# A routed mixture-of-experts loop on one core: the order of two pieces of TensorE's work in each step

## The chip, the cores and the metric

The kernel runs on one core of a Trainium2 chip. The metric is the device time of one execution in microseconds (us). The names used here: PE is TensorE, ACT is ScalarE, DVE is VectorE, POOL is GpSimd, SP is SyncE, which issues most of the DMAs.

## The reference, cut to what matters

One layer of a model with 1152 tokens of 1024 features (1024 latent tokens, 128 context tokens). Its first half is a mixer, which the change leaves alone. The second half sends each token through one shared expert and through 8 of 64 routed experts:

```
scores = sigmoid(x @ w_router); 8 experts per token, limited to 4 groups
w = scores of the chosen, divided by their sum, x 2.5
sort the 1152 * 8 assignments by expert, pad each expert to blocks of 128 rows
for each block (xb, e):
    y = (silu(xb @ w_gate[e]) * (xb @ w_up[e])) @ w_down[e]     # 1024 -> 256 -> 1024
routed = sum over a token's assignments of w * y
out = layer_norm(ALPHA * x + g2 * (routed + shared))
```

All in float32. Weights of one expert: gate and up 1 MB each, down 1 MB.

## The kernel before, in words

Each engine has a program of its own, written out by hand; semaphores order them. Nothing is planned by a tool: on each engine the instructions run in the order in which the code issues them.

Float32 products are made from parts: each operand is split into a high part (a rounded copy, made by ACT) and a low part (the rest, made by DVE or POOL), and `products` makes three matmuls for each chunk of 128 (high with high, high with low, low with high).

Blocks of 128 rows are numbered b. Blocks 0 to 8 are the shared expert's (`NT` = 9), blocks 9 and up are the routed ones, j = b - 9. There are 104 routed blocks in this data, and 64 experts, so some blocks bring a new expert and the others go on with the one before. `routed_steps` is a loop over j, which every engine runs; p = b mod 2 picks one of two buffers.

PE in step b (L942 to L950):
- `gate_up(b)`: 24 matmuls of block b with gate and up into PSUM bank 2 + p. It waits for `xT_ready` (the block turned and split) and `gu_low` (its weights split).
- `turn_h(b-1)`: 2 transposes of the hidden rows of block b-1 into bank 6.
- `turn_x(b+2)`: 8 transposes of the gathered rows of block b+2 into banks 0 and 1. It waits for the gather (`xg_in`) and for `xT_ready` of block b+1, which frees the banks.
- `down(b-2)`: 12 matmuls with the down weights into banks 4 and 5. It waits for `hT_ready`, for `y_ready` of block b-3 (the banks are read) and for `d_low`.

ACT in step b (L809 to L818): `silu(b)` (L768); `h_high(b-1)` (L745); `x_high(b+2)` (L740), which waits for turn_x(b+2); if block b+2 has a new expert, `gate_up_high`, two copies (L681), which waits for `gu_landed`; `routed_out(b-2)` (L762), which reads banks 4 and 5 behind down(b-2), waits also until the scatter of block b-4 has landed and raises `y_ready`; if block b has a new expert, `down_high` (L686).

DVE in step b (L1231 to L1238): `gate(b)` (L1193), `h_low(b-1)` (L1188), `x_low(b+2)` (L1183), `next_gather` (L1199), `gate_up_low` for a new expert (L1027, two pieces), `next_scatter` (L1204).

POOL in step b (L657 to L664): `gather(b+4)` (L632), which waits for turn_x(b+2) and `next_gather`; `down_low` for a new expert (L619); `scatter(b-2)` (L650), which adds the block's result to the accumulator in DRAM.

SP runs a loop of its own over the experts (L558 to L568): it waits until gate and up of the one have landed and tells ACT (`publish_gu`, L517), waits for `gu_low` and loads gate and up of the next into the freed half, waits for `d_low` and loads the next down (L493), and tells ACT of the down that has landed (L521). There are two buffers for raw weights and two for split ones.

Of the kernel before, what the change touches and what calls it, by code (L numbers as in the profile page):

```python
# [124 lines left out]
def build(nc, A, out_prompt, out_sample, out_state, stage=9, dbg=None):  # L125

    ctx = ExitStack()
    with ctx:
# [320 lines left out]
        def is_block(b, n):  # L449
            return isinstance(b, int) and b == n  # L450

        def at_least(eng, s, value):

            if not isinstance(value, int) or value > 0:
                eng.wait_ge(s, value)
# [373 lines left out]
        def phase3_pe(pe, project):  # L829
# [50 lines left out]
            def products(dst, lhs, rhs, chunks):  # L880

                terms = [(j, a, b) for j in range(chunks) for a, b in ((0, 0), (0, 1), (1, 0))]
                for t, (j, a, b) in enumerate(terms):
                    last = mm(dst, lhs(a, j), rhs(b, j), start=(t == 0), stop=(t == len(terms) - 1))  # L884
                return last
# [10 lines left out]
            def expert(j):  # L896
                if isinstance(j, int) and j < 0:
                    return 0, 0
                x = expert_of(pe, j)
                return x, pe.snap(x % 2)  # L900

            def gate_up(b, p, j):

                x, q = expert(j)
                pe.wait_ge(xT_ready, b + 1)
                pe.wait_ge(gu_low, x + 1)
                w = [gu_split(q, s).rearrange("p (t c n) -> p t c n", t=2, c=KD) for s in range(2)]
                products(ps[:, 2 + p, :].rearrange("p (t n) -> p t n", t=2),
                         lambda s, c: xT[:, p, s, c * P:(c + 1) * P], lambda s, c: w[s][:, :, c, :], KD).then_inc(gu_mm, 1)

            def turn_h(b, p):

                pe.wait_ge(h_ready, b + 1)
                at_least(pe, hT_ready, b)
                for c in range(2):
                    last = pe.transpose(ps[:, 6, c * P:(c + 1) * P], h_sb[:, p, c * P:(c + 1) * P], ident)  # L916
                last.then_inc(ht_mm, 1)

            def down(b, p, j):

                x, q = expert(j)
                pe.wait_ge(hT_ready, b + 1)
                at_least(pe, y_ready, b)
                pe.wait_ge(d_low, x + 1)
                v = [d_split(q, s).rearrange("p (c n) -> p c n", c=2) for s in range(2)]
                for h in range(2):
                    last = products(ps[:, 4 + h, :], lambda s, c: hTe[:, p, s, c * P:(c + 1) * P],
                                    lambda s, c: v[s][:, c, h * 512:(h + 1) * 512], 2)
                last.then_inc(y_mm, 1)

            def turn_x(b, p, j):

                if isinstance(b, int) and b < NT:
                    pe.wait_ge(rows_in[p], 16 * (b // 2 + 1))
                else:
                    pe.wait_ge(xg_in[p], 8 * (j - (p + 1) % 2) + 16)
                at_least(pe, xT_ready, b)
                for c in range(KD):
                    last = pe.transpose(ps[:, c // 4, (c % 4) * P:(c % 4 + 1) * P], xg[:, p, c * P:(c + 1) * P], ident)  # L939
                last.then_inc(x_t, 1)  # L940

            def step(b, p, j):  # L942
                gate_up(b, p, j)
                turn_h(b - 1, 1 - p)
                if is_block(j, 0):
                    down(b - 2, p, j - 2)
                    turn_x(b + 2, p, j + 2)
                else:
                    turn_x(b + 2, p, j + 2)
                    down(b - 2, p, j - 2)  # L950

            pe.wait_ge(y3_used, NT)
            turn_x(0, 0, -NT)
# [2 lines left out]
            for b in range(NT):  # L956
                p = b % 2
# [40 lines left out]
                if b == 6:  # L998
                    pe.wait_ge(nb_ready, 2)
                    mm(ps[:, 7, 0:1], cmp_b[:, 0:P], skip, start=True, stop=True)  # L1000
                    mm(ps[0:NBP - P, 7, 1:2], cmp_b[:, P:NBP], skip, start=True, stop=True)
                    mm(ps[0:1, 7, 4 * E:4 * E + NBP], ones[0:E, :], cmp_b, start=True, stop=True).then_inc(rank_mm, 1)
            last = routed_steps(pe, step)
            turn_h(NT + last + 1, (NT + 1) % 2)
            for u in range(2):
# [1251 lines left out]
```

## Time and profile before

| | us |
|---|---|
| median of 3 runs | 1798.75 |
| lowest and highest of them | 1797.79, 1806.94 |
| the profiled execution | 1792.3 |
| its span, first to last instruction | 1790.7 |
| PE busy | 1687.4 |
| DVE busy | 936.6 |
| ACT busy | 847.4 |
| POOL busy | 778.4 |

The profile is of one execution, and the rows below come from it. A row of the timeline says that an instruction group began at so many us from the span's start. The mixer takes the time up to about 600 us, the routed blocks run from about 700 to 1700 us, and then the final normalization follows.

### The profile page before, as it was taken

The numbers are of one execution on the slowest core, as the hardware profiler recorded it, in microseconds if no ns is written. First come the engines' busy times: TensorE is split into PE (matmuls) and PEld (weight loads), VectorE is DVE, ScalarE is ACT, GpSimd is POOL, SyncE is SP. The second block draws the span as 40 slices with busy tenths as digits, with TensorE's granted clock in tenths as the row PEclk, the third lists the DMA queues.
The fourth block names the chain that finished last, engine by engine and source line by source line (L and its number), as shares of the span: only waits on it lengthen the run. The fifth ranks groups of instructions, "written<-read, shape, count | busy, mean of one in ns | idle before, by whom it ended". The sixth has DMA issues, their size and how long they took to land.

```text
span 1790.7 us, 32687 instructions
## 1 busy us (share of the span) xinstructions
PE 1687.4 (94%) x8612; PEld 1317.1 (74%) x8613; DVE 936.6 (52%) x1466; ACT 847.4 (47%) x950; POOL 778.4 (43%) x445
## 2 busy tenths in 40 slices
PE   6999999999899899999999999999999999999944
PEld 2677778888455588888888787888888877878821
DVE  7532311158478885445546455454644655555528
ACT  2321012262032443556667667575656666767622
POOL 2230000300003555547556656676557566766620
PEclk9999999999999899999999999999999999999968
DMA  8515531020652374677979898898888888988776
GB/s 350 179 50 176 177 118 39 24 98 24 235 188 95 98 233 154 235 207 250 328 237 306 274 304 273 271 311 271 285 252 260 284 272 282 294 295 275 224 245 260
DMA packets 102448, 390.78 MB, mean 218 GB/s; under 512 B 21667, under 2 KB 38304, under 8 KB 74624
## 3 DMA queue, kind: packets, MB, share of 16 engines
q1 hardware_dynamic: 62576, 289.25, 43.7%
q0 software_dynamic: 37232, 91.44, 20.2%
q10 hardware_dynamic: 2592, 9.44, 1.9%
q8 instruction: 32, 0.52, 0.1%
q14 instruction: 16, 0.13, 0.0%
HBM read 339.94 MB, written 84.72 MB: 237 GB/s over the span
## 4 chain that ended last, share of the span: by engine, by line
PE 71%; DVE 9%; DMA 9%; issue 4%; ACT 3%; POOL 2%; ACTq 1%; SPq 1%; DVEq 0%; POOLq 0%
PE ps L884 38%; PE ps L2069 12%; DMA arena<-hx_dram,arena 6%; PE ps L939 5%; PE ps L2210 4%; PE ps L1992 2%; DMA acc_dram<-arena 2%; POOL d_split L619 1%; PE ps L916 1%; PE ps L2200 1%; PE ps L2042 1%; PE ps L2104 1%; DVE arena L1334 1%; PE ps L2165 1%; DVE small L1643 1%
## 5 line engine op out<-in xcount | busy, mean ns | idle before, releaser
L884 PE MATMUL ps<-gu_split,xT 128*128 (+1 forms) x2712 | 636.1, 390 | 0.1
L884 PEld LDWEIGHTS ps<-gu_split,xT 128*128 128x128 f32 x2712 | 508.5, 188 | 108.2 <-issue 3.0
L619 POOL TENSOR_TENSOR d_split<-raw,d_split (+1 forms) x65 | 299.4, 4607 | 153.2 <-ACT d_split L686 152.8
L884 PE MATMUL ps<-d_split,hTe 128*128 (+1 forms) x1356 | 341.3, 401 | 14.6 <-ACT arena L762 12.4
L1027 DVE TENSOR_TENSOR gu_split<-raw,gu_split (+1 forms) x130 | 293.3, 2298 | 97.8 <-ACT gu_split L681 97.8
L884 PEld LDWEIGHTS ps<-d_split,hTe 128*128 128x128 f32 x1356 | 249.3, 190 | 65.7 <-issue 18.9
L681 ACT ACTIVATE gu_split<-raw (+1 forms) x130 | 241.9, 1909 | 27.3 <-SPq L517 18.3
L650 POOL DMA_INDIRECT acc_dram<-arena x104 | 177.2, 1704 | 130.0 <-DVE arena L1204 100.0
L632 POOL DMA_INDIRECT arena<-hx_dram,arena x108 | 148.3, 1373 | 132.8 <-DVE arena L1199 102.6
L1193 DVE TENSOR_TENSOR arena<-ps,arena 128x256 f32<-128x256 f32 x113 | 70.4, 623 | 257.4 <-ACT arena L768 257.0
L1183 DVE TENSOR_TENSOR xT<-ps,xT 128x1024 fp32r<-128x1024 f32 x115 | 140.7, 1224 | 99.9 <-ACT xT L740 99.8
L2069 PE MATMUL ps<-hT_split,w_split 128*128 128x512 f32 (+1 forms) x816 | 189.9, 390 | 0.0
L2069 PEld LDWEIGHTS ps<-hT_split,w_split 128*128 128x128 f32 x816 | 150.2, 188 | 37.1 <-issue 7.1
L762 ACT ACTIVATE arena<-ps,arena 128x1024 f32<-128x1024 f32 x104 | 114.9, 1105 | 111.3 <-DMA acc_dram<-arena 65.0
L740 ACT ACTIVATE xT<-ps 128x1024 fp32r<-128x1024 f32 x115 | 118.2, 1028 | 64.6 <-PE ps L939 64.6
L613 POOL DMA_INDIRECT list_dram<-arena x72 | 80.5, 1119 | 141.2 <-DVE arena L1104 120.2
L768 ACT ACTIVATE arena<-ps 128x256 f32<-128x256 f32 x113 | 43.3, 383 | 200.0 <-PE ps L884 197.4
L939 PE MATMUL ps<-const,arena 128*128 128x128 f32 x920 | 121.7, 276 | 15.6 <-DVE arena L1134 7.7
L2210 PE MATMUL ps<-arena 128*128 128x512 f32 x288 | 128.6, 601 | 3.5 <-DVE arena L1134 2.9
L686 ACT ACTIVATE d_split<-raw (+1 forms) x65 | 124.1, 1909 | 13.5 <-SPq L521 9.6
L939 PEld LDWEIGHTS ps<-const,arena 128*128 128x128 f32 x920 | 104.7, 142 | 19.0 <-issue 10.9
L2210 PEld LDWEIGHTS ps<-arena 128*128 128x128 f32 x288 | 54.1, 192 | 66.9 <-issue 62.3
(317 smaller groups left out, 1435.9 us busy)
## 6 DMA issues: line engine op xcount, KB each, us to landing
raw<-w_exp_gate SPq DMA_DIRECT2D x64, 1024.0 KB
raw<-w_exp_up SPq DMA_DIRECT2D x64, 1024.0 KB
raw<-w_exp_down SPq DMA_DIRECT2D x64, 1024.0 KB, 7.0
arena<-w_ada SPq DMA_DIRECT2D x16, 1024.0 KB, 4.9
arena<-x_dram SPq DMA_DIRECT2D x18, 512.0 KB, 10.9
arena<-acc_dram SPq DMA_DIRECT2D x18, 512.0 KB, 11.3
arena<-ada_halves SPq DMA_DIRECT2D x4, 2048.0 KB, 24.4
w_raw<-w_in SPq DMA_DIRECT2D x16, 512.0 KB, 4.7
```

Of the source, the lines that this page charges most:

```text
L619: tt(d_split(q, 1), raw_d(q), d_split(q, 0).bitcast(F32), ALU.subtract).then_inc(d_low, 1)
L632: pool.indirect_dma_start(out=xg[:, p, :], out_offset=None, in_=hx_dram, in_offset=bass.IndirectOffsetOnAxis(ap=gidx[:, p:p + 1], axis=0), ...
L650: pool.indirect_dma_start(out=acc_dram[p], out_offset=bass.IndirectOffsetOnAxis(ap=sidx[:, p:p + 1], axis=0), in_=yb[:, p, :], in_offset=N ...
L681: a(gu_split(q, 0, half * (GU // 2), GU // 2), raw_gu(q, half), ACT.Copy).then_inc(gu_high, 1)
L686: a(d_split(q, 0), raw_d(q), ACT.Copy).then_inc(d_high, 1)
L740: a(xT[:, p, 0, :].rearrange("p (h x) -> p h x", h=2), ps[:, 0:2, :], ACT.Copy).then_inc(xT_high, 1)
L884: last = mm(dst, lhs(a, j), rhs(b, j), start=(t == 0), stop=(t == len(terms) - 1))
L939: last = pe.transpose(ps[:, c // 4, (c % 4) * P:(c % 4 + 1) * P], xg[:, p, c * P:(c + 1) * P], ident)
L1027: last = tt(part(1), raw_gu(q, half), part(0).bitcast(F32), ALU.subtract)
L1183: tt(two(xT[:, p, 1, :]), ps[:, 0:2, :], two(xT[:, p, 0, :].bitcast(F32)), ALU.subtract).then_inc(xT_ready, 1)
L2069: last = mm(dst, lhsT, rhs, start=(t == 0), stop=(t == len(terms) - 1))
L2210: last = mm(ps[:, 2 * (i % 2) + h, :], yT[:, j, tile(i)], w_out[:, j, h * 512:(h + 1) * 512], start=(start and j == chunks[0]), stop=(j == 1))
```

## The change

In PE's step the down product of block b-2 is made ahead of the transposes of block b+2 in every step. Before, only the step j = 0 had this order. No other engine's code changes.

```
             def step(b, p, j):
                 gate_up(b, p, j)
                 turn_h(b - 1, 1 - p)
-                if is_block(j, 0):
-                    down(b - 2, p, j - 2)
-                    turn_x(b + 2, p, j + 2)
-                else:
-                    turn_x(b + 2, p, j + 2)
-                    down(b - 2, p, j - 2)
+                down(b - 2, p, j - 2)
+                turn_x(b + 2, p, j + 2)
```

## Rows read from the trace of the kernel before

**Rows 1.** The page, part 1: busy us of each engine, share of the span, instructions.
```profile
PE 1687.4 (94%) x8612; PEld 1317.1 (74%) x8613; DVE 936.6 (52%) x1466; ACT 847.4 (47%) x950; POOL 778.4 (43%) x445
```

**Rows 2.** Timeline, one step: start us, us, engine, line, operation, count [idle before <-releaser].
```profile
1204.38 1.03 ACT L740 ACTIVATE xT<-ps 128x1024 fp32r<-128x1024 f32 x1 [0.43 <-PE ps L939]
1205.47 3.73 ACT L681 ACTIVATE gu_split<-raw  x2
1206.91 5.61 PE L884 MATMUL ps<-gu_split,xT 128*128 x24
1207.91 4.56 DVE L1027 TENSOR_TENSOR gu_split<-raw,gu_split  x2 [1.19 <-ACT gu_split L681]
1209.11 1.09 ACT L762 ACTIVATE arena<-ps,arena 128x1024 f32<-128x1024 f32 x1
1212.36 0.38 PE L916 MATMUL ps<-const,arena 128*128 128x128 f32 x2
1212.58 1.04 PE L939 MATMUL ps<-const,arena 128*128 128x128 f32 x8
1213.37 2.98 PE L884 MATMUL ps<-d_split,hTe 128*128 x12
1213.65 1.03 ACT L740 ACTIVATE xT<-ps 128x1024 fp32r<-128x1024 f32 x1 [0.43 <-PE ps L939]
1214.83 3.72 ACT L681 ACTIVATE gu_split<-raw  x2 [0.16 <-issue]
...
1216.19 5.61 PE L884 MATMUL ps<-gu_split,xT 128*128 x24
```

**Rows 3.** Timeline of PE, the step j = 0, which already has the other order.
```profile
712.24 5.71 PE L884 MATMUL ps<-gu_split,xT 128*128 x24
...
717.92 2.99 PE L884 MATMUL ps<-d_split,hTe 128*128 128x512 f32 x12
720.74 1.04 PE L939 MATMUL ps<-const,arena 128*128 128x128 f32 x8
721.53 5.72 PE L884 MATMUL ps<-gu_split,xT 128*128 x24
```

**Rows 4.** Timeline of PE, the last gate_up of the routed loop.
```profile
1692.04 5.61 PE L884 MATMUL ps<-gu_split,xT 128*128 x24
```

**Rows 5.** Groups of ACT, 715 to 1700 us: busy us, mean ns | idle before, releasers.
```profile
L681 ACT ACTIVATE gu_split<-raw x126 | 234.5, 1909 | 25.8 <-SPq L517 18.3 <-issue 5.6
...
L762 ACT ACTIVATE arena<-ps,arena 128x1024 f32<-128x1024 f32 x101 | 111.6, 1105 | 96.9 <-DMA acc_dram<-arena 58.2 <-PE ps L884 38.4 <-issue 0.4
L740 ACT ACTIVATE xT<-ps 128x1024 fp32r<-128x1024 f32 x104 | 106.9, 1028 | 51.6 <-PE ps L939 51.6
```

**Rows 6.** Waits of PE, 700 to 1700 us: us in total, times, longest.
```profile
PE ps L939 <- DMA arena<-hx_dram,arena: 7.5, 11, 1.6
PE ps L884 <- ACT arena L762: 4.6, 4, 2.0
```

**Rows 7.** Timeline around the fourth new expert in a row.
```profile
989.39 4.59 POOL L619 TENSOR_TENSOR d_split<-raw,d_split  x1 [3.78 <-ACT d_split L686]
...
996.26 3.71 ACT L681 ACTIVATE gu_split<-raw  x2 [4.67 <-SPq L517]
...
999.88 1.09 ACT L762 ACTIVATE arena<-ps,arena 128x1024 f32<-128x1024 f32 x1
...
1001.27 3.04 PE L884 MATMUL ps<-d_split,hTe 128*128 x12 [1.32 <-ACT arena L762]
```

**Rows 8.** Waits of all engines, 700 to 1700 us: ACT for SP's queue.
```profile
ACT gu_split L681 <- SPq L517: 18.3, 4, 5.1
```

**Rows 9.** Timeline of ACT, a routed_out that waits for a scatter.
```profile
1237.59 1.12 ACT L762 ACTIVATE arena<-ps,arena 128x1024 f32<-128x1024 f32 x1 [4.37 <-DMA acc_dram<-arena]
```

**Rows 10.** Timeline of PE, the down product behind the longest pause.
```profile
1593.78 4.61 PE L884 MATMUL ps<-d_split,hTe 128*128 x12 [1.99 <-ACT arena L762]
```

**Rows 11.** Stretches: us, busy us of PE, PEld, DVE, ACT, POOL, PEclk, DMA share, GB/s.
```profile
1594.00:1597.00 3.00, 3.00 (x8) 2.32 (x9) 2.77 (x5) 2.71 (x4) 1.38 (x1) 0.50 0.99 397
```

## The prediction

> **What bounds the kernel now.** I began with the page [rows 1]: TensorE (PE) is busy 94% of the span. The routed part runs from about 700 to 1700 us. A share over the span doesn't say what a step waits for, so next came one routed step in order of time [rows 2]. In it PE starts gate_up at 1206.91, turn_h at 1212.36, turn_x at 1212.58, the down product at 1213.37 and the next gate_up at 1216.19. That is 5.45 + 0.22 + 0.79 + 2.82 = 9.28 us with no idle time. Most steps have this length, so PE's own order fills them.
>
> The first gate_up behind step j = 0 begins at 721.53 [rows 3], that of the last step at 1692.04 [rows 4]. Between the two lie 102 periods: x_high, ScalarE's copy of what turn_x made (L740), runs 104 times [rows 5], once ahead of the first of these gate_ups and once behind the last. 1692.04 - 721.53 - 102 x 9.275 = 24.5 us is all the idle and lost time of the stretch. The table of waits for PE [rows 6] names what can be seen of it: 7.5 us ahead of turn_x for gathered rows, 4.6 us ahead of the down product for ScalarE's routed_out (L762). What is left comes in steps next to these, as later starts and longer rows. So a better order can win at most 24.5 us here, and I looked for what a worse one could lose.
>
> **The loop that the order touches.** down(b-2) waits for y_ready, that is for routed_out(b-3), because all down products use PSUM banks 4 and 5. ScalarE (ACT) runs routed_out(b-3) in its own step b-1, in program order behind x_high(b+1) and, where step b-1 brings a new expert, behind the two copies of gate_up_high (L681). x_high(b+1) waits for turn_x(b+1). Today turn_x stands ahead of the down product, so the copy has a down product, a gate_up, a turn_h and the next turn_x to cover it. In rows: routed_out is over at 1209.11 + 1.09 = 1210.20, the down product starts at 1213.37 [rows 2]. That is a cushion of 3.2 us, 2.9 after the hand-off below.
>
> **What moves.** No instruction is added or removed. (1) In steps j >= 1 the twelve matmuls of down move ahead of the eight of turn_x. PE's own cost of the new order can be read, since step j = 0 has it already [rows 3]: gate_up 712.24, down 717.92, turn_x 720.74, next gate_up 721.53. That is 9.29 us against 9.275, so about 0.6 us for the steps without a new expert.
>
> (2) turn_x is issued 2.82 us later in its step, and with it everything that hangs on it: x_high on ACT, x_low and next_gather on VectorE, the gather on GpSimd (POOL). And since each engine runs its own list in order, what is queued behind these moves too: gate_up_high, routed_out, down_high, gate_up_low, down_low, the scatter, and through their semaphores the weight loads on SP's queue. Seen from turn_x these are all as far away as before; it is PE's gate_up, turn_h and down that come earlier as seen from it. gate_up needs gate_up_low of the step before last, which ends 1207.91 + 4.56 = 1212.47 against x_high's start at 1204.38 [rows 2], 8.1 us behind it; the gate_up that uses it now comes at least 9.0 us behind it, so it still fits, by 0.9 us.
>
> (3) The down product doesn't fit. From turn_x to the next down there is now 0.79 (turn_x) + 5.68 (gate_up and turn_h, from [rows 3]) = 6.47 us. The chain behind turn_x in a step with a new expert: 1.07 us to x_high (1212.58 to 1213.65), 1.09 or 1.18 to gate_up_high (1204.38 to 1205.47, 1213.65 to 1214.83), 3.64 to routed_out (1205.47 to 1209.11), 1.09 for it [rows 2], and 0.30 to the first matmul of down (999.88 + 1.09 to 1001.27, [rows 7]). With 1.14 for the second, this is 7.24 us. PE stands for 0.77 us, and the loop is closed: these 7.24 and the down product, 2.82 us, lead to the next turn_x. The period is 10.06 us, 0.785 above 9.275. In a step without a new expert the chain is 3.64 us shorter and fits.
>
> gate_up_high has 126 instructions in the stretch, two for each expert, so 63 such steps [rows 5]: 63 x 0.785 = 49.5 us. The hand-off of 0.30 is what PE needed where it had long waited. If a shorter wait costs half of it, and the down product meets its data 0.03 sooner, the step loses 0.6 us. On the other side a restart may cost something of its own: the down product behind the wait at 1001.27 took 3.04 us and not 2.98, and the next gate_up's first instructions may be late as well; half a hand-off more makes 0.95. So 38 to 60 us.
>
> (4) Four times ACT waited for a landed gate and up [rows 8], 18.3 us in total. These are fourth new experts in a row. The chain is on SP: it issues load_down only when POOL's down_low is over (989.39 + 4.59 = 993.98), and tells ACT of the next gate and up, by the code, only after that (996.26, behind 4.67 us of waiting, [rows 7]). From turn_x this is the same distance, but the step before is 0.785 us longer, so of 18.3 us 18.3 - 4 x 0.785 = 15.2 stay. So far the cushion took 2.8 us of each; now all reaches PE. Bounds: 8 (half is hidden because SP gets through earlier) to 18.3.
>
> (5) routed_out also waits for the scatter before the last. In a step without a new expert it has to start at most 4.0 us behind x_high's start. At 1237.59 it came 1.03 + 4.37 = 5.4 us behind it [rows 9]; with one longer step between it makes 4.6. Most others have two longer steps in front. I take 2 us in all, 0 to 4.
>
> (6) The tail: the last scatters hang on x_high of the last step, which is now 2.8 us later as seen from PE's end: +2.8 us.
>
> (7) PE's clock. Once, behind 1.99 us of idle, the down product ran 4.61 us [rows 10] and not 2.98 [rows 2], at a granted clock of 0.50, the lower level of 1.2 GHz [rows 11]; behind 1.32 us of idle it kept its length (3.04, [rows 7]). Under (4) PE will stand 3.8 to 5 us four times: about 3 x 1.6 = 4.8 us, 0 to 6.4.
>
> (8) The old waits go. Gathers start at the same distance from turn_x, and steps are longer, so they land in time. I take all 24.5 us off, 20 at least.
>
> **Sum**, against the profiled execution (1792.3 us, span 1790.7): 49.5 + 0.6 + 15.2 + 2 + 2.8 + 4.8 - 24.5 = +50.4 us, so 1842.7. The median of the runs shown is 1798.75, 6.45 above that execution; I put the change on it: 1849.2 us.
>
> **Rivals.** A, faster: down fills the time in which PE waits for gathered rows, and routed_out never ends last. For it: 11 waits for rows [rows 6], each with a ready down product behind it. Against it: the chain of 7.24 us against 6.47 in (3), and that a gather's start is tied to turn_x. It decides if that chain is under 6.5. It gives at most -24.5 + 2.8 = -22: 1777 us, and it isn't slower anywhere.
>
> B, no change: the loss exists but is half of mine, with the weight loads hidden as well: the hand-off of 0.30 costs nothing where PE waits for less than 1 us. 63 x 0.485 = 30.6, + 2.8, - 24.5: +8.9 us, 1807.7 us. Against it: nothing in the rows hides (4), and each hand-off seen took 0.3.
>
> C, much slower: every one of the 63 pauses drops PE's clock. Price 1.6 us each [rows 10]: 63 x 1.6 = 101 us on top, less the 4.8 of (7): 1945 us. Against it: the 3.04 us behind 1.32 us of idle. The Trainium skill, page TensorE: Matmul & The Clock Gate, section HAM oscillation, warns of just this, pauses in a loop that send PE back to its slow state each time. [...]
>
> D, the weight chain gets longer: gate_up_low no longer fits its 0.9 us and adds a wait of its own. At 1 us in each of the 63 steps, 1912 us; the margin is read from one row and so rough. Against it: with a period of 10.06 the margin is 1.7.
>
> That the edit doesn't reach the steps isn't possible: only j = 0 is exempt.
>
> **Chances.** Forecast 0.84, A 0.05, B 0.05, C 0.03, D 0.03. Low end of the forecast: 38 + 0.6 + 8 + 2.8 - 24.5 = +25, 1823.5; high end: 60 + 0.6 + 18.3 + 4 + 2.8 + 6.4 - 20 = +72, 1871. I give 1822 to 1871. A measurement of this kernel can tell about 0.5% (9 us). Faster by more: 0.05 (A). Within: 0.05 (B). Slower: 0.90.
>
> **What would show it.** In the changed kernel PE's wait for L762 ahead of the down product should be met some 60 times, with about 0.7 to 0.8 us each and four long ones, 60 to 70 us in all against 4.6 now. The wait for gathered rows should be near none. Periods of gate_up should be 10.06 with a new expert and 9.28 without. ACT's wait for PE ahead of routed_out (38.4 us in [rows 5]) should vanish. If down starts 6.5 us behind turn_x in steps with a new expert, (3) is wrong and A or B holds. If granted clock falls outside the four places, C. If matmuls of gate_up wait for L1027, D.

## The result

The changed kernel takes 1852.64 us (median of four runs, 1849.68 to 1855.04), the kernel before 1801.24 us beside it (1797.79 to 1806.94). The ratio is 1.0284 (95% interval 1.0258 to 1.0311): slower by 51 us. The forecast was 1849.2 us, in a range of 1822 to 1871.

The profiled execution of the changed kernel took 1852.43 us, its span is 1850.8 us. That is 60.1 us above the span before, 9 us more than the medians differ, since the execution profiled before was a quick one of its kernel. The lines of the page that changed most, to be set beside [rows 1]: busy us and share of each engine; chain of work that ended last; groups with busy us, mean ns and, behind the second bar, idle us before them and the releaser.

```profile
PE 1713.8 (93%) x8612; PEld 1326.3 (72%) x8613; DVE 931.1 (50%) x1466; ACT 841.2 (45%) x950; POOL 758.0 (41%) x445
...
PE 59%; ACT 10%; issue 9%; DVE 8%; DMA 7%; ACTq 5%; POOL 1%; SPq 1%; DVEq 0%; POOLq 0%
...
L884 PE MATMUL ps<-d_split,hTe 128*128 (+1 forms) x1356 | 351.0, 409 | 58.3 <-ACT arena L762 57.0
```

PE's share hardly moved (94% to 93%), but ACT now has a tenth of the chain that ended last, and the down product (PE, L884, from d_split) stood idle for 57.0 us because of routed_out (ACT, L762). All waits of PE between 700 and 1760 us (total us, times, longest), against [rows 6]:

```profile
PE ps L884 <- ACT arena L762: 50.1, 62, 4.6
PE ps L884 <- ACT arena L752: 0.3, 1, 0.3
PE ps L884 <- issue: 0.2, 1, 0.2
```

Four waits for routed_out became 62, and the eleven waits for gathered rows are gone. The next rows are the timeline of PE and ACT in two steps with a new expert, the same order of events as in [rows 2]: start us, us, engine, line, operation, [idle before <-releaser].

```profile
1071.28 1.04 PE L939 MATMUL ps<-const,arena 128*128 128x128 f32 x8
1072.07 5.72 PE L884 MATMUL ps<-gu_split,xT 128*128 x24
1072.35 1.03 ACT L740 ACTIVATE xT<-ps 128x1024 fp32r<-128x1024 f32 x1 [3.18 <-PE ps L939]
1073.44 3.72 ACT L681 ACTIVATE gu_split<-raw  x2
1077.06 1.09 ACT L762 ACTIVATE arena<-ps,arena 128x1024 f32<-128x1024 f32 x1
1077.63 0.38 PE L916 MATMUL ps<-const,arena 128*128 128x128 f32 x2
...
1078.45 3.04 PE L884 MATMUL ps<-d_split,hTe 128*128 x12 [0.44 <-ACT arena L762]
...
1081.33 1.04 PE L939 MATMUL ps<-const,arena 128*128 128x128 f32 x8
1082.13 5.72 PE L884 MATMUL ps<-gu_split,xT 128*128 x24
1082.41 1.03 ACT L740 ACTIVATE xT<-ps 128x1024 fp32r<-128x1024 f32 x1 [1.90 <-PE ps L939]
1083.58 3.72 ACT L681 ACTIVATE gu_split<-raw  x2
1087.21 1.10 ACT L762 ACTIVATE arena<-ps,arena 128x1024 f32<-128x1024 f32 x1
...
1088.71 3.02 PE L884 MATMUL ps<-d_split,hTe 128*128 x12 [0.65 <-ACT arena L762]
1091.57 1.04 PE L939 MATMUL ps<-const,arena 128*128 128x128 f32 x8
```

Read it as one loop: turn_x (L939, 1071.28), x_high (L740), the two copies (L681), routed_out (L762) until 1078.15, the down product at 1078.45, the next turn_x at 1081.33. It is closed: 10.05 us, and 10.24 us in the second turn. PE had begun turn_h (L916) at 1077.63. In a plain step, one without a new expert, the down product starts 0.14 us behind that:

```profile
1092.37 5.72 PE L884 MATMUL ps<-gu_split,xT 128*128 x24
1097.92 0.38 PE L916 MATMUL ps<-const,arena 128*128 128x128 f32 x2
1098.06 2.99 PE L884 MATMUL ps<-d_split,hTe 128*128 x12
```

So here it could have started at 1077.77, 0.68 us before it did.

Where the loop's time went, from the starts of gate_up (the same 102 periods as in the prediction, first and last 725.02 and 1751.24): 1026.2 us against 970.5 before and 946.0 without any loss.

| periods in the changed kernel | how many | above 9.275 us |
|---|---|---|
| 9.31 to 9.40 us, all without a new expert | 37 | 1.5 |
| 10.00 to 10.35 us, a new expert (mean 10.15) | 56 | 48.9 |
| 15.20, 15.26, 15.74 and 16.76 us, the fourth new expert in a row | 4 | 25.9 |
| 11.13 us, a new expert whose copies ACT began 1 us late | 1 | 1.9 |
| 9.71 to 9.88 us, two with a new expert and two without | 4 | 2.1 |

In the step of 11.13 us the weights were not late: SP had told ACT of them at 1260.30, and the copies began at 1286.52. What took longer was a small table read (TENSOR_LOAD) by ACT's sequencer ahead of them, 1.15 us where the same read takes 0.28 us a step later. The trace doesn't show why.

### The profile page after: what moved, and what is told of

The parts are those of the page before. It is cut to its first block, busy times and chain, and to the rows that moved or that the text cites. A ratio compares the mean times of both kernels' runs of the same rounds, so it can differ in the third digit from the quotient of the medians.

```text
span 1850.8 us, 32687 instructions
## 1 busy us (share of the span) xinstructions
PE 1713.8 (93%) x8612; PEld 1326.3 (72%) x8613; DVE 931.1 (50%) x1466; ACT 841.2 (45%) x950; POOL 758.0 (41%) x445
## 4 chain that ended last, share of the span: by engine, by line
PE 59%; ACT 10%; issue 9%; DVE 8%; DMA 7%; ACTq 5%; POOL 1%; SPq 1%; DVEq 0%; POOLq 0%
PE ps L884 27%; PE ps L2065 12%; DMA acc_dram<-arena 6%; PE ps L939 4%; ACT gu_split L681 4%; PE ps L2206 4%; ACT arena L762 3%; ACTq L459 3%; PE ps L1988 2%; PE ps L2196 1%; POOL d_split L619 1%; PE ps L2038 1%; PE ps L2161 1%; PE ps L2100 1%; ACT const L707 1%
## 5 line engine op out<-in xcount | busy, mean ns | idle before, releaser
L884 PE MATMUL ps<-gu_split,xT 128*128 (+1 forms) x2712 | 647.8, 394 | 0.0
L884 PEld LDWEIGHTS ps<-gu_split,xT 128*128 128x128 f32 x2712 | 502.5, 188 | 100.8 <-issue 0.3
L884 PE MATMUL ps<-d_split,hTe 128*128 (+1 forms) x1356 | 351.0, 409 | 58.3 <-ACT arena L762 57.0
L884 PEld LDWEIGHTS ps<-d_split,hTe 128*128 128x128 f32 x1356 | 254.9, 194 | 122.2 <-issue 74.1
L740 ACT ACTIVATE xT<-ps 128x1024 fp32r<-128x1024 f32 x115 | 118.1, 1027 | 330.0 <-PE ps L939 330.0
L681 ACT ACTIVATE gu_split<-raw (+1 forms) x130 | 241.9, 1908 | 24.5 <-SPq L517 15.7
L650 POOL DMA_INDIRECT acc_dram<-arena x104 | 165.2, 1588 | 153.0 <-DVE arena L1200 117.4
L632 POOL DMA_INDIRECT arena<-hx_dram,arena x108 | 140.3, 1299 | 200.7 <-DVE arena L1195 171.5
L762 ACT ACTIVATE arena<-ps,arena 128x1024 f32<-128x1024 f32 x104 | 114.7, 1103 | 41.5 <-DMA acc_dram<-arena 29.9
L939 PE MATMUL ps<-const,arena 128*128 128x128 f32 x920 | 121.3, 276 | 8.0 <-DVE arena L1130 7.6
L939 PEld LDWEIGHTS ps<-const,arena 128*128 128x128 f32 x920 | 108.7, 142 | 22.7 <-DVE arena L1130 7.9
L707 ACT ACTIVATE const<-arena,small 128x1024 f32<-128x1024 f32 x27 | 31.0, 1148 | 124.0 <-DVE small L1113 124.0
```

The lines of the kernel that those rows point to most:

```text
L632: pool.indirect_dma_start(out=xg[:, p, :], out_offset=None, in_=hx_dram, in_offset=bass.IndirectOffsetOnAxis(ap=gidx[:, p:p + 1], axis=0), ...
L650: pool.indirect_dma_start(out=acc_dram[p], out_offset=bass.IndirectOffsetOnAxis(ap=sidx[:, p:p + 1], axis=0), in_=yb[:, p, :], in_offset=N ...
L681: a(gu_split(q, 0, half * (GU // 2), GU // 2), raw_gu(q, half), ACT.Copy).then_inc(gu_high, 1)
L762: a(yb[:, p, :].rearrange("p (h x) -> p h x", h=2), ps[:, 4:6, :], ACT.Copy, scale=w_t[:, bass.ds(j, 1)])\
```

## The experiments

All times are given as a ratio to the kernel before, timed on the same chip. In these kernels the line numbers can be up to four above or below those of the changed kernel.

### a1: routed_out ahead of the copies

```
                 x_high(b + 2, p)
-                if_new(act, j + 2, gate_up_high)
                 if isinstance(j, int) and j < 2:
                     shared_out(b - 2, p)
                 else:
                     routed_out(b - 2, p, j - 2)
+                if_new(act, j + 2, gate_up_high)
                 if_new(act, j, down_high)
```

> The changed kernel, with one thing moved on ACT: in each routed step routed_out runs ahead of gate_up_high instead of behind it. My theory (the down product waits for routed_out, which is held by the two copies of a new expert) expects PE's waits for L762 to fall from 62 to a few, since routed_out now ends about 2.3 us behind the start of x_high, against 5.1 us at which the down product can start. It also expects a new wait in its place: gate_up_low moves back by the 1.1 us of routed_out, ends 9.2 us behind x_high and meets gate_up at 9.0, so gate_up should wait some 0.3 us in each of 63 steps, and routed_out's own wait for a scatter should now hold the copies in runs of three or four new experts. In all about 25 us above the kernel before (1.014 of it), half of the loss of the change. The rival (the loss comes with the order of PE's work itself, not through routed_out) expects no gain: 1.028.

Measured: 1864.12 us, ratio 1.0349 (1.0323 to 1.0376). Not faster than the changed kernel but slower by 0.6%. Both expectations missed the time. The waits of a1, 700 to 1780 us, in total us, times, longest; the last line is from the same table for PE alone:

```profile
DVE gu_split L1023 <- ACT gu_split L681: 193.1, 64, 7.6
...
ACT arena L762 <- DMA acc_dram<-arena: 99.0, 61, 5.6
...
PE ps L884 <- DVE gu_split L1023: 53.4, 32, 4.5
...
PE ps L884 <- ACT arena L762: 5.6, 4, 2.5
```

The wait that the theory names did vanish (62 to 4). The one that it named as the new one came, but far larger: 53.4 us, where the whole loss of a1 was to be 25. routed_out waits for the scatter of the block two before (99.0 us, 61 times; 23.3 us, 15 times in the changed kernel), and now the copies stand behind that wait. The timeline of one such step:

```profile
1236.70 1.12 ACT L762 ACTIVATE arena<-ps,arena 128x1024 f32<-128x1024 f32 x1 [3.00 <-DMA acc_dram<-arena]
...
1237.83 3.72 ACT L681 ACTIVATE gu_split<-raw  x2
...
1240.27 4.50 DVE L1023 TENSOR_TENSOR gu_split<-raw,gu_split  x2 [5.25 <-ACT gu_split L681]
...
1245.14 5.11 PE L884 MATMUL ps<-gu_split,xT 128*128 x15 [3.04 <-DVE gu_split L1023]
```

Behind 3.00 us of waiting for the scatter on ACT stand 3.04 us on PE. So this run showed that the copies' place sets which wait PE has, and that it isn't free to move them. It doesn't show by itself that the loss of the change comes through routed_out, since the time didn't fall.

### b1 and b2: a little more work on ACT, under either order

```
                 for half in range(2):
-                    a(gu_split(q, 0, half * (GU // 2), GU // 2), raw_gu(q, half), ACT.Copy).then_inc(gu_high, 1)
+                    for c0, w in ((0, 1024), (1024, 512), (1536, 512)):
+                        last = a(gu_split(q, 0, half * (GU // 2) + c0, w), raw[:, bass.ds(q * EW + half * (GU // 2) + c0, w)], ACT.Copy)
+                    last.then_inc(gu_high, 1)
```

> The kernel before, in which ACT makes each half of gate_up_high in three pieces instead of one (1024, 512 and 512 columns): the same data, more fixed cost, some 0.6 to 0.7 us more on ACT for each new expert, all of it ahead of routed_out. With PE's old order the cushion ahead of the down product is about 2.9 us, so my theory expects next to nothing: 0 to +6 us (1.000 to 1.003), the few us from the places where the cushion was already used up. The rival (ACT's work counts wherever it stands, since ACT limits the steps with a new expert) expects 63 x 0.65, some 40 us, 1.023.

> The changed kernel with the same three-piece copies on ACT. With the down product ahead of turn_x the cushion is gone, and each us on ACT ahead of routed_out is a us of the step: my theory expects 63 x 0.65, about 40 us, on top of the changed kernel, so some 1.05 of the kernel before. The rival (a fixed loss of the order, of restarts of PE) expects no more than the changed kernel has, 1.028.

Measured: b1 (old order) 1809.52 us, 1.0053 (1.0034 to 1.0072); b2 (new order) 1873.06 us, 1.0410 (1.0386 to 1.0434). The work added was smaller than I wrote. The copies' group on ACT in b2, 715 to 1780 us (busy us, mean ns, behind the bar the idle before it), against [rows 5]:

```profile
L682 ACT ACTIVATE gu_split<-raw x378 | 257.8, 761 | 19.9 <-SPq L517 15.7 <-issue 0.4
```

257.8 - 234.5 = 23.3 us for 63 experts, 0.37 us each. Under the new order this came back whole: 1.0410 - 1.0284 is 0.0126, 22.7 us, give or take some 6 us by the two intervals, and the 102 periods took 22.8 us more in the trace (1049.0 against 1026.2). Under the old order 9.5 us came back, two fifths. So each us ahead of routed_out is about a us of time in the new order: that is what the theory claims, and a fixed loss of the order can't give it. But the old order isn't indifferent, against what I had expected (0 to 6 us). The waits of PE in b1 say where it went:

```profile
PE ps L941 <- DMA arena<-hx_dram,arena: 18.2, 15, 3.0
...
PE ps L886 <- ACT arena L764: 13.7, 5, 6.1
```

18.2 us for gathered rows (7.5 in [rows 6]) and 13.7 for routed_out (4.6). (The two profiled executions differ by 19.8 us and the medians by 10, so these rows say where the time went better than how much.) The 15 waits for gathered rows have more than one path behind them. Ahead of four of them the gather was issued right behind down_low and a scatter, with POOL busy all the time; ahead of nine POOL had been idle for some 1.5 us until VectorE's next_gather (L1201) was done; two are of neither kind. So the cushion of 2.9 us protects the down product, but not the gathers. By which way ACT's longer copies delay most of them, no run here shows.

The Trainium skill, page ScalarE: Activation LUTs, section What ACT_TABLE_LOAD costs, gives an activation with immediate operands 186 ns and 0.833 ns for each column, less 93 ns where one follows another. Four added pieces at 186 - 93 = 93 ns make 0.37 us, an estimate by that page, and the trace agrees with its 0.37.

### c1 and c2: ACT hears of the landed weights from the DMA

```
-            sp.dma_start(raw_gu(slot, 0), gate.rearrange("(p j) n -> p (j n)", p=P)).then_inc(gu_in[slot], 16)
+            sp.dma_start(raw_gu(slot, 0), gate.rearrange("(p j) n -> p (j n)", p=P)).then_inc(gu_landed, 16)
...
-                act.wait_ge(gu_landed, nx + 1)
+                act.wait_ge(gu_landed, 32 * nx + 32)
```

The load of up has the same change. SP waits on the same semaphore before it issues the next load of gate and up, where before it waited on one for each buffer.

> The changed kernel, in which ACT waits for the landing of gate and up on the DMA's own semaphore, so that it no longer hears of it from SP, whose list stands at the wait for down_low. In the changed kernel the four fourth new experts in a row have steps of 15.2 to 16.8 us, each 5 to 6.6 us above a step with a new expert. If SP's list is what held the news, the four long steps become 10.1 us, the four falls of the granted clock in them go too, and the time falls by about 22 us (1.016 of the kernel before). If the weights themselves land late, as a rival has it (the DMA engines are busy about 0.9 there), it stays within 5 us of the changed kernel.

> The kernel before, in which ACT waits for the landing of gate and up on the DMA's own semaphore and no longer hears of it from SP (the same edit as in c1_after_direct, where it took 22 us off the changed kernel). In the kernel before, the steps around the four fourth new experts lose 1.4 to 4 us each, some 14 us with what they push into the gathers behind them and the one fall of the clock. So 12 to 14 us should go: 0.992 of the kernel before. If these steps are bound by the weights' own arrival, nothing goes: 1.000.

Measured: c1 (new order) 1829.83 us, 1.0173 (1.0150 to 1.0196), 20 us below the changed kernel where I had expected 22. c2 (old order) 1785.83 us, 0.9939 (0.9916 to 0.9962), as expected within its interval and the fastest kernel of this study. What PE still waits for in c2, 700 to 1690 us:

```profile
PE ps L938 <- DMA arena<-hx_dram,arena: 3.8, 6, 1.0
PE ps L883 <- issue: 0.4, 2, 0.3
```

The waits for routed_out are gone there, and half of those for gathered rows, against [rows 6]. The first timeline is the fourth new expert in a row in the changed kernel, the same place as in [rows 7]; the second that place in c1.

```profile
1006.72 4.62 POOL L619 TENSOR_TENSOR d_split<-raw,d_split  x1 [3.79 <-ACT d_split L686]
...
1011.50 0.33 SPq L493 DMA_DIRECT2D raw<-w_exp_down  x1
...
1013.60 3.71 ACT L681 ACTIVATE gu_split<-raw  x2 [3.72 <-SPq L517]
...
1017.21 1.09 ACT L762 ACTIVATE arena<-ps,arena 128x1024 f32<-128x1024 f32 x1
...
1018.61 4.60 PE L884 MATMUL ps<-d_split,hTe 128*128 x12 [4.10 <-ACT arena L762]
```

```profile
1009.13 3.72 ACT L680 ACTIVATE gu_split<-raw  x2 [0.35 <-DMA raw<-w_exp_up]
1012.76 1.10 ACT L761 ACTIVATE arena<-ps,arena 128x1024 f32<-128x1024 f32 x1
...
1014.15 2.08 PE L883 MATMUL ps<-d_split,hTe 128*128 x8 [0.74 <-ACT arena L761]
```

In the first, down_low ends at 1011.34, SP's load of down goes out at 1011.50, and the news of weights follows. By the trace's semaphore records the last part of these weights had landed at 1010.02, and SP's message to ACT left at 1013.24. In the second the copies wait 0.35 us, now for the DMA itself. The four long periods are gone (the longest in c1 is 10.86 us), and the granted clock stays up: the mean from 700 to 1700 us is 0.99 in the changed kernel and 1.00 in c1. The four long steps, then, came from SP's list, and late weights account for at most 0.35 us in the step shown.

### h1, h2 and h3: the copy of up on VectorE

```
             def gate_up_high(nx):
-                for half in range(2):
-                    a(gu_split(q, 0, half * (GU // 2), GU // 2), raw_gu(q, half), ACT.Copy).then_inc(gu_high, 1)
+                a(gu_split(q, 0, 0, GU // 2), raw_gu(q, 0), ACT.Copy).then_inc(gu_high, 1)
             def gate_up_low(nx):
+                dve.wait_ge(gu_landed, nx + 1)
+                dve.tensor_copy(gu_split(q, 0, GU // 2, GU // 2), raw_gu(q, 1)).then_inc(gu_high_up, 1)
                 for half in range(2):
-                    dve.wait_ge(gu_high, 2 * nx + half + 1)
+                    dve.wait_ge(gu_high_up if half else gu_high, nx + 1)
```

In h2 and h3 the landing is waited for as in c1, with 32 * nx + 32.

> The changed kernel, in which VectorE makes the high part of up, and ACT only that of gate. The same result; the chain from turn_x over ACT to the next down product is 1.8 us shorter, some 5.4 us against the 6.5 that PE needs. My theory (the loss of the change is this chain being 0.8 us too long in 63 steps) expects PE's waits for L762 to vanish from the ordinary steps with a new expert, and the time to fall by some 40 us, to about 1.006 of the kernel before; what stays are the four steps in which SP's list holds the weights, and steps in which routed_out waits for a scatter. If VectorE's own list becomes too long (it gets 1.1 to 2.2 us more, and gate_up_low may end behind 9.0 us), PE's gate_up waits for L1023 or its like instead, up to 0.5 us in each of the 63 steps. The rival (a loss of the order as such) expects 1.028.

> The changed kernel with both edits: VectorE makes the high part of up, and ACT and VectorE wait for the landing of gate and up on the DMA's own semaphore. My theory leaves no large wait of PE: only the 0.04 us by which PE's new order is longer, about 4 us, some waits of routed_out for a scatter, and the tail. About 0.997 of the kernel before. If another limit stands right behind the two (the gathers and scatters on POOL, the DMA engines, VectorE), it stays above 1.005.

> The kernel before with the same two edits, PE's old order kept. In the old order ACT's copies have a cushion of 2.9 us, so that taking the copy of up off ACT should win little by itself; through an earlier down_high, down_low and gather it may take a few us of PE's waits for gathered rows. I expect the gain of the direct wait and a little more, 0.990 to 0.992. Set against h2_after_up_dve_direct it gives the price of PE's order where no chain on ACT is too long: my theory says 0 to 0.005 for the old order.

Measured: h1 (changed kernel with this edit) 1805.60 us, 1.0040 (1.0015 to 1.0066); h2 (with the edit of c1 as well) 1796.01 us, 0.9983 (0.9963 to 1.0004); h3 (h2 with PE's old order) 1790.98 us, 0.9957 (0.9938 to 0.9976). The waits of PE in h1, 700 to 1690 us:

```profile
PE ps L883 <- ACT arena L761: 18.8, 10, 3.5
PE ps L883 <- issue: 0.7, 2, 0.5
```

62 waits became 10, and 44 us of the 51 (1.0284 to 1.0040) went, with PE's order left as the change has it. Four of the ten are the fourth new experts in a row, 12.4 us in all; the other six stand behind a routed_out that waited for a scatter. In h1 72 of the 102 periods are between 9.30 and 9.40 us, against 37 in the changed kernel. VectorE's list didn't become too long: PE has no wait for gate_up_low. That settles the cause: the order costs this much only because ACT's chain from turn_x to the next down product is longer than PE's way there. The same copy, moved where PE's old order stands, wins nothing (c2 against h3), so it is no gain that any order would have had.

h2 and h3 differ in PE's order alone, and the medians differ by 5 us (0.26%). The intervals of their ratios overlap; the ten runs of each set directly against each other give 5.4 us, 95% interval about 1.5 to 9.3, so a small price of the order itself remains, as expected (0 to 0.005). With the long chain in place, c1 and c2, the same pair of orders differs by 42 us (1.0173 against 0.9939). h3 missed its expectation: it was to be better than c2, at 0.990 to 0.992, and is not. The best version keeps PE's old order and ACT's copies, and has the direct wait alone.

## Why the prediction was right, point by point

(1) PE's own order. Forecast 9.29 us for a plain period, from the one step that had the order; measured 9.31 or 9.32. Right, 0.02 us small.

(3) The loop through ACT. Forecast 7.24 us from turn_x to the down product and a period of 10.06. Measured 7.17 (1071.28 to 1078.45) and 7.38 (1081.33 to 1088.71), periods of 10.05 and 10.24. The mechanism, the steps and their number are as forecast. The size is off in every second step. The loop's body holds two steps (p = 0 and p = 1), each with instructions of its own. In the one the copies start 1.08 us behind x_high's start and the hand-off from routed_out to PE is 0.30 us; in the other it's 1.17 to 1.22 us and 0.40 us (1088.31 to 1088.71). The mean step with a new expert loses 0.87 us, I had 0.785: 5 us in all. b2 and h1 bear the mechanism out from both sides, by a longer and a shorter chain.

(4) SP's list. ACT waited 15.7 us in four places for news of weights in the changed kernel (18.3 in [rows 8]); I had 15.2. The landing at 1010.02 against the message at 1013.24, and c1, show the cause.

(7) The clock. This term was too small, and what it measured lies outside its own bounds. Forecast three falls of 1.6 us behind the long pauses, 4.8 us and at most 6.4; there were four, and they cost 7.6 us (of the 25.9 us of the four periods 18.2 are the later starts of their down products, and 0.1 is PE's own order). Three of these down products took 4.60 or 4.61 us; the fourth fall lasted longer and cost 2.7 us by itself:

```profile
1522.26 5.48 PE L884 MATMUL ps<-d_split,hTe 128*128 x12 [4.50 <-ACT arena L762]
```

The stretch behind the pause that ended at 1018.61 (us, busy us of PE, PEld, DVE, ACT, POOL, PEclk, DMA share, GB/s):

```profile
1019.00:1022.00 3.00, 3.00 (x10) 2.35 (x9) 2.36 (x4) 1.65 (x3) 1.52 (x1) 0.58 1.01 351
```

The four periods together lost 25.9 us; (3), (4) and (7) had given them 3.1 + 15.2 + 4.8 = 23.1. The other 58 pauses, 0.28 to 1.53 us long, left the clock alone, so rival C is out. The Trainium skill, page TensorE: Matmul & The Clock Gate, section HAM oscillation, doesn't back C either: the pauses that it tells of are several times as long as these, and the prediction had stretched its warning to every pause. The four pauses of 4.0 to 4.6 us, each with its fall, agree with it.

(5) Scatter waits: 2 us forecast, 1.0 us seen, in the two periods of 9.77 and 9.85 us.

(6) The tail: from the last gate_up to the end of the span 98.7 us before and 99.6 after, 0.9 us where I had 2.8. The same stretch is 97.1 to 99.1 us in the other profiles with the old order and 99.1 to 99.8 in those with the new, so it varies by as much as the term; what hid the rest stays open.

(8) The old waits: forecast to vanish wholly, and they did, but the reason that I gave was at best half of it. I said that gathers land in time because the steps are longer. In h2 most steps are 9.3 us long and PE has no wait for gathered rows either. A reason that the rows offer: in the new order the down product is over before x_high, so in 28 of 38 plain steps routed_out starts 1.0 to 1.9 us behind x_high, where 2.8 us or more was the rule before, and down_high, down_low and the gather behind them come earlier; ACT's 38.4 us of waiting for PE ahead of routed_out [rows 5] are gone. That is argued, not shown by a run of its own, and in h2 only 13 of 40 plain steps have it so early. So rival A's gain was real in kind, whatever brought it: it is the 24.5 us that (8) took off, and it was outweighed.

In the loop the terms come to 80.2 us lost (the table) against 72.1 forecast, less 24.5: 55.7 against 47.6. Of the 8 us between them, 5 are (3) and 3 are the four long periods, the clock above all. The part ahead of it ran 3.5 us longer in this execution, 725.02 against 721.53, with no change of code there; in the other runs' profiles it ends between 721.6 and 731.0, under either order. The total of 60.1 us in the spans is above the forecast of 50.4, the difference of the medians, 51.4, is on it. So part of how near the forecast came is luck: the loop's loss was 8 us small, and the execution that I started from was below its kernel's median.

Of the rivals, B (half the stall) is out by the measured 0.87 us, D by the list of waits, which has no wait of PE for gate_up_low. D's mechanism did appear in a1.

## What to carry to other kernels

When two pieces of work on a busy engine trade places, follow the loop through the other engines: from what the moved piece releases, through everything queued ahead in program order, back to what the other piece waits for. If that loop is longer than the engine's own period, the difference is paid each time, however idle the other engine is on average (ACT was busy 47%). And look at who carries the news that data has landed: here a queue that stood at another wait cost up to 5 us at a time, and a direct wait made the old kernel 0.6% faster.

## What the runs showed of the hardware that I had not expected

The hand-off from an ACT instruction that ends to the first matmul behind it took 0.29 to 0.30 us in one of the two steps of the loop's body and 0.40 to 0.41 us in the other, steadily over the 56 steps. It goes with the code of the step, then, and not with the length of the wait.

In the loop of the changed kernel all four pauses of PE of 4.0 to 4.6 us were followed by the lower granted clock, and none of the 58 pauses of 0.28 to 1.53 us was. Between these lengths the pause alone doesn't tell. The kernel before lost its clock behind 1.99 us [rows 10], and h1 lost it behind 2.55 us and kept it behind 2.94 us:

```profile
1002.68 4.60 PE L883 MATMUL ps<-d_split,hTe 128*128 x12 [2.55 <-ACT arena L761]
...
1120.77 3.00 PE L883 MATMUL ps<-d_split,hTe 128*128 x12 [2.94 <-ACT arena L761]
```
